# First block's token ids ahead of the other slots, and the rows' low part behind the first weights' low part, in a decoder layer with routed experts

## The chip, the cores and the metric

One core of one Trainium2 chip. The metric is the device time of one execution in microseconds (us); before, it is 670.03, the median of three runs (669.58 to 670.36).

## What is computed

One layer over 544 tokens of width 1024: 512 of a prompt and 32 new ones (8 sequences of 4). A token mixer (an HGRN2 recurrence beside a gated short convolution), a LayerNorm, then a mixture of 16 experts of which each token uses two, and a LayerNorm. The part that matters here:

```
def grouped_moe(x, w_router, router_bias, w_gate, w_up, w_down):
    xt = x.reshape(B * T, D)
    probs = jax.nn.softmax(xt @ w_router + router_bias, axis=-1)
...
    g_idx = lax.top_k(grp_score, 1)[1][:, 0]
    top_w, top_i = lax.top_k(jnp.where(emask, probs, -1.0), TOP_K)
    top_w = top_w / jnp.sum(top_w, axis=-1, keepdims=True)
    gates = jnp.sum(one_hot(top_i, N_EXPERTS) * top_w[..., None], axis=1)
    for e in range(N_EXPERTS):
        h = jax.nn.silu(xt @ w_gate[e]) * (xt @ w_up[e])
        y = y + gates[:, e:e + 1] * (h @ w_down[e])
```

The kernel computes only the chosen pairs of token and expert: it sorts tokens into blocks of 128 slots, one block for each expert (and up to 8 more for experts with over 128 tokens), gathers each block's rows and runs the block's expert on them.

## The kernel before

The program is written engine by engine; what stands first in an engine's list runs first, and engines wait for each other by semaphores. Each float32 factor is split into a high part (ScalarE, a rounding copy to fp32r) and a low part (VectorE, the difference), and a product is three matmuls: high by high, high by low, low by high. So every weight chunk and every gathered block passes ScalarE, then VectorE, then TensorE (PE).

**From router to first rows.** VectorE makes the softmax and the two choices of each token (lines 1321 to 1362). PE counts, with a triangle of ones, each token's rank inside its expert (lines 1890 to 1894, into `bank[4]`, semaphore `s_rk`). VectorE turns ranks into slots: block number and row in the block (lines 1367 to 1387), then into two tables of indicators, `row_hot` (which row of a block) and `in_blk` (which block, times the token's number), one half for first choices and one for second choices (lines 1389 to 1394, semaphore `s_hot`). PE multiplies them, twenty small matmuls of 24 columns (lines 1898 to 1905), and `bank[5]` holds the token's number for each of 128 rows and 24 blocks. VectorE copies it to the integer table `ids` (line 1396, semaphore `s_ids`). GpSimd (POOL) waits for that and issues the indirect DMAs `gather(0)` and `gather(1)` (lines 669 to 681) from the DRAM copy of the normed rows into `xg`.

**Fillers.** `keep_clock(n)` (line 1883) is n matmuls of 128 by 512 on old data, whose result nobody reads. Before, PE runs 16 ahead of the ranks, 12 behind them, and 28 behind the table.

**Block 0.** PE transposes the gathered rows (`x_turn`, line 1908, semaphore `m_t`), ScalarE makes the high part (`x_hi`, line 933), VectorE the low part (`x_lo`, line 1443, semaphore `m_tl`). `step(0, 0)` on PE then waits for `m_tl` and runs `gate_up` (line 1925) four times: gate's first and second half of K, then `x_turn` of block 1, then up's first and second half, 12 matmuls each. Each of the four waits for its weight chunk's low part, by the counter `m_lo`: the first three are `first_lo(0)` to `first_lo(2)` on VectorE (line 1430), the fourth is the first operation of VectorE's own `step(0, 0)` (`mlo`, line 1438). VectorE's list at this point, before:

```
            first_lo(0)
            first_lo(1)
            first_lo(2)
            x_lo(0, 0)
            overflow_table()
            order_slots()
            step(0, 0)
```

`overflow_table` and `order_slots` (lines 1398 to 1425) are small operations that prepare the blocks beyond 16 and the final gathering of outputs. Behind block 0 all blocks are alike: on PE the gates of block n, the transposes of block n-1's hidden part, its down products, and so on, to block 15.

**Weights.** SP loads chunks of 1 MB into a ring of eight places in `raw`. The first seven are loaded ahead. Block 1's up halves and block 2's first gate half wait for the first gather (line 559) and for `m_lo` of 1, 2 and 3; the eighth chunk waits for `m_t`, and each later one for the `m_lo` seven behind it.

Of the kernel before, what the change touches and what calls it, by code (L numbers as in the profile page):

```python
# [29 lines left out]
U32 = mybir.dt.uint32  # L30
ALU = mybir.AluOpType
# [3 lines left out]
P = 128  # L35
# [3 lines left out]
NS = DB * DS  # L39
T = SEQ + NS  # L40
HT = T // 2
NTT = (T + P - 1) // P
# [9 lines left out]
E, TOPG, FF = 16, 4, 512  # L52
# [3 lines left out]
NBLK = E + NOV  # L56
# [66 lines left out]
def build(nc, a):  # L123
# [5 lines left out]
    with ctx:  # L129
# [14 lines left out]
        def fa(off, n):  # L144
            return FA[:, off:off + n]
# [57 lines left out]
        def half(off, n):  # L203
            return fa(off, n // 2).bitcast(BF16)
# [5 lines left out]
        tri_h, ones_h, iota_h, choice = half(H0, P), half(H0 + 64, P), half(H0 + 128, P), half(H0 + 192, NTT * E + E)  # L210
        row = half(H0 + 256, 2 * NTT)
        xg = [fa(56 * K, D), fa(60 * K, D)]
        wr = fa(Z0, KT * E).rearrange("p (k e) -> p k e", k=KT)
# [394 lines left out]
        def _(pool):  # L608
# [60 lines left out]
            def gather(bi, par):  # L669


                pool.indirect_dma_start(  # L672
                    out=xg[par], out_offset=None, in_=x1_dram,
                    in_offset=bass.IndirectOffsetOnAxis(ap=ids[:, bi:bi + 1].bitcast(U32), axis=0)).then_inc(m_xg[par], 16)

            pool.wait_ge(s_x1s, 16 * NTT)
            pool.wait_ge(s_ids, 1)
            gather(0, 0)
            gather(1, 1)
            pool.wait_ge(m_t, 1)  # L680
# [360 lines left out]
        def _(dve):  # L1041
# [244 lines left out]
            nc.vector.tensor_copy(iota_h, const[:, C_IO:C_IO + P])  # L1286
            nc.vector.memset(choice[:, 4 * E:NE + E], 0.0)
            for tt in range(NTT):
                add_mix(0, tt)
                if tt == 1:  # L1290
                    lo(NCH + 2)
                if tt < H:
                    new_states(tt)
# [43 lines left out]
            def first_max(out, vals, mxv, order, n, top):  # L1337
# [24 lines left out]
            link(tt_(gw[:, NTT:2 * NTT], m2, tf[:, 8:8 + NTT], ALU.mult))  # L1362

            dve.wait_ge(s_rk, 1)
            in_tile, cnt = bank[4][:, 0:NE], bank[4][:, NE:NE + E]
            full = small[:, SM_BLK + 1:SM_BLK + NTT].unsqueeze(1).broadcast_to([P, E, 4])
            link(tt_(more, cnt.unsqueeze(2).broadcast_to([P, E, 4]), full, ALU.is_gt))
            link(nc.vector.tensor_reduce(nb[:, 1:1 + E], more, AX, ALU.add))
            link(nc.vector.tensor_tensor_scan(before, ones[:, 0:E], nb[:, 0:E], 0.0, ALU.mult, ALU.add))
            tt_(t3(base), in_tile.rearrange("p (t e) -> p t e", t=NTT),  # L1370
                small[:, SM_POS:SM_POS + E].unsqueeze(1).broadcast_to([P, NTT, E]), ALU.add)
# [17 lines left out]
            for n in range(2):  # L1389
# [4 lines left out]
                    row[:, sl].unsqueeze(2).broadcast_to([P, NTT, P]), ALU.is_equal).then_inc(s_hot, 1)  # L1394
            dve.wait_ge(s_tab, 1)
            nc.vector.tensor_copy(ids[:, :], bank[5][:, 0:NBLK]).then_inc(s_ids, 1)  # L1396
# [92 lines left out]

            first_lo(0)  # L1490
            first_lo(1)
            first_lo(2)
            x_lo(0, 0)
            overflow_table()
# [75 lines left out]
        def _(pe):  # L1570
# [323 lines left out]
            last.then_inc(s_rk, 1)  # L1894


            keep_clock(12)
            for n in range(2):
                pe.wait_ge(s_hot, n + 1)
# [80 lines left out]

            keep_clock(28)
            x_turn(0, 0)
# [85 lines left out]
```

## Time and profile before

| | us |
|---|---|
| three timed runs: median (lowest, highest) | 670.03 (669.58, 670.36) |
| span of the profiled execution, first to last instruction | 668.1 |
| what lies around the span, by the median | 1.9 |
| PE busy in the span | 638.2 (96%) |
| VectorE (DVE) busy | 514.8 (77%) |
| ScalarE (ACT) busy | 351.1 (53%) |
| GpSimd (POOL) busy | 150.5 (23%) |

The profiled execution's own time is given as its span; times of the parts are counted from the span's start. The routing lies at 322 to 336 us, block 0 begins at 345 us, and blocks 0 to 15 fill most of the rest. A row of a timeline gives start, duration, engine, line and operation, the names of what is written and read, and in brackets how long the engine had been idle and who ended that. "PEclk" is the granted clock of TensorE as a share of full speed: 1.00 is 2.4 GHz, 0.50 is 1.2 GHz. The end of a matmul is modelled, and a row of several merges them.

### The profile page before, as it was taken

The page shows a single profiled execution, that of the slowest core. Times are in us where ns is not written, and L with a number is a line of the kernel's source. Part 1 is how long each engine was busy: PE and PEld are TensorE (multiplying, and loading weights), DVE is VectorE, ACT ScalarE, POOL GpSimd, SP SyncE. Part 2 cuts the span into 40 slices and gives each one's busy share as a digit, 9 for nine tenths or more (in the row PEclk, how much of TensorE's full clock was granted, in tenths as well). Part 3 has the DMA queues.
Part 4 walks back from the last instruction along what each step waited for, and adds up shares of the span by engine and source line. Part 5 has one row for each costly group of instructions (what it writes and reads, how often), then busy time and mean ns, then how long its engine had stood idle before and what let it go on. Part 6 is the DMA issues. An engine that isn't in the chain of part 4 may idle for free.

```text
span 668.1 us, 9642 instructions
## 1 busy us (share of the span) xinstructions
PE 638.2 (96%) x3813; PEld 543.2 (81%) x3813; DVE 514.8 (77%) x599; ACT 351.1 (53%) x353; POOL 150.5 (23%) x81
## 2 busy tenths in 40 slices
PE   8999999988999999999789999999999999999894
PEld 5999899988998896588668888888888888888651
DVE  4325446699767586877669999999999999999787
ACT  4538423322226252003307787777777777777733
POOL 0000504422312521300031211112212222200657
PEclk9999999999999999999779999999999999999997
DMA  8982112111611224098257999999999999998453
GB/s 282 379 303 64 64 64 64 64 64 64 189 64 64 86 82 137 13 340 340 72 216 297 393 378 410 421 404 409 412 410 416 395 419 406 419 408 323 134 168 134
DMA packets 48994, 163.16 MB, mean 244 GB/s; under 512 B 4342, under 2 KB 23626, under 8 KB 36668
## 3 DMA queue, kind: packets, MB, share of 16 engines
q1 hardware_dynamic: 42092, 137.22, 54.0%
q0 software_dynamic: 6864, 25.43, 10.2%
q8 instruction: 25, 0.41, 0.3%
q14 instruction: 13, 0.11, 0.0%
HBM read 142.67 MB, written 19.96 MB: 243 GB/s over the span
## 4 chain that ended last, share of the span: by engine, by line
PE 88%; DVE 7%; ACT 2%; POOL 1%; issue 1%; DMA 1%; SPq 0%; DVEq 0%
PE bank L1925 27%; PE bank L1937 13%; PE bank L1650 7%; PE bank L1651 7%; PE bank L1807 5%; PE bank L1643 5%; PE bank L1687 4%; PE bank L1915 2%; PE bank L1842 1%; PE bank L1887 1%; PE bank L2029 1%; PE bank L1947 1%; PE bank L1817 1%; PE bank L2041 1%; PE bank L1614 1%; PE bank L1615 1%
## 5 line engine op out<-in xcount | busy, mean ns | idle before, releaser
L1438 DVE TENSOR_TENSOR RA<-FA,RA 128x2048 fp32r<-128x2048 f32 x93 | 212.8, 2289 | 20.7 <-ACT RA L928 20.1
L928 ACT ACTIVATE RA<-FA 128x2048 fp32r<-128x2048 f32 x93 | 179.0, 1925 | 43.1 <-PE bank L1925 27.1
L1925 PE MATMUL bank<-RA 128*128 128x512 f32 x768 | 186.1, 398 | 2.0 <-DVE RA L1443 2.0
L1925 PEld LDWEIGHTS bank<-RA 128*128 128x128 f32 x768 | 142.2, 190 | 33.0 <-issue 2.3
L1650 PE MATMUL bank<-RA 128*128 128x272 f32 x432 | 109.1, 290 | 0.0
L1651 PE MATMUL bank<-RA 128*128 128x272 f32 x432 | 108.5, 288 | 0.0
L1937 PE MATMUL bank<-RA 128*128 128x512 f32 x384 | 89.9, 390 | 1.4 <-DVE RA L1448 1.4
L1937 PEld LDWEIGHTS bank<-RA 128*128 128x128 f32 x384 | 72.0, 188 | 16.5 <-DVE RA L1448 1.6
L1650 PEld LDWEIGHTS bank<-RA 128*128 128x128 f32 x432 | 81.5, 189 | 0.2 <-issue 0.2
L1651 PEld LDWEIGHTS bank<-RA 128*128 128x128 f32 x432 | 81.4, 188 | 0.0
L1072 DVE TENSOR_TENSOR RA<-FA,RA 128x2048 fp32r<-128x2048 f32 (+1 forms) x18 | 48.6, 2698 | 26.9 <-ACT RA L775 26.6
L775 ACT ACTIVATE RA<-FA 128x2048 fp32r<-128x2048 f32 (+1 forms) x18 | 33.6, 1868 | 50.4 <-PE bank L1651 26.7
L672 POOL DMA_INDIRECT FA<-x_by_token,ids x16 | 40.7, 2545 | 78.0 <-DVE ids L1396 59.5
L689 POOL DMA_DIRECT2D y_by_slot<-FA x14 | 8.1, 578 | 209.0 <-DVE FA L1455 209.0
L1807 PE MATMUL bank<-RA 128*128 128x512 f32 x192 | 46.9, 398 | 0.0
L1643 PE MATMUL bank<-RA 128*128 128x256 f32 x384 | 46.9, 282 | 0.0
L1643 PEld LDWEIGHTS bank<-RA 128*128 128x128 f32 x384 | 46.0, 188 | 0.8 <-issue 0.4
L1807 PEld LDWEIGHTS bank<-RA 128*128 128x128 f32 x192 | 35.5, 188 | 10.2 <-issue 2.3
L625 POOL TENSOR_TENSOR FA<-FA 128x1024 f32<-128x1024 f32 (+1 forms) x7 | 16.6, 2368 | 109.4 <-PE bank L1687 66.0
L825 ACT ACTIVATE FA<-FA 128x2048 f32<-128x2048 f32 (+1 forms) x7 | 13.6, 1947 | 49.4 <-POOL FA L626 49.4
L1687 PE MATMUL bank<-FA 128*128 128x128 f32 x256 | 30.7, 277 | 3.9 <-DVE FA L1135 3.9
L1687 PEld LDWEIGHTS bank<-FA 128*128 128x128 f32 x256 | 29.4, 192 | 4.4 <-DVE FA L1135 4.3
(271 smaller groups left out, 795.6 us busy)
## 6 DMA issues: line engine op xcount, KB each, us to landing
FA<-w_up SPq DMA_DIRECT2D x32, 1024.0 KB, 7.4
FA<-w_gate SPq DMA_DIRECT2D x32, 1024.0 KB, 7.1
FA<-w_down SPq DMA_DIRECT2D x32, 1024.0 KB, 7.8
FA<-w_in SPq DMA_DIRECT2D x13, 1024.0 KB, 5.1
y_by_slot<-FA POOLq DMA_DIRECT2D x14, 512.0 KB, 7.4
y_by_slot<-FA POOLq DMA_DIRECT2D x1, 5120.0 KB, 21.0
FA<-w_out SPq DMA_DIRECT2D x4, 1024.0 KB, 5.0
FA<-x_prompt SPq DMA_DIRECT2D x8, 256.0 KB, 5.4
```

Source lines behind the costliest of these rows:

```text
L672: pool.indirect_dma_start(out=xg[par], out_offset=None, in_=x1_dram, in_offset=bass.IndirectOffsetOnAxis(ap=ids[:, bi:bi + 1].bitcast(U32) ...
L775: nc.scalar.activation(split[o % 2][0][:, cs], raw[o % 3][:, cs], ACT.Copy).then_inc(s_hi, 1)
L928: nc.scalar.activation(split[split_slot(bi, j)][0], raw[place], ACT.Copy).then_inc(m_hi, 1)
L1072: tt_(split[o % 2][1][:, cs], raw[o % 3][:, cs], f(split[o % 2][0][:, cs]), ALU.subtract).then_inc(s_lo, 1)
L1438: tt_(sl[1], raw[place], f(sl[0]), ALU.subtract).then_inc(m_lo, 1)
L1643: last = mm(pb[:, 0:CW], xT[x_][:, kt, tok(j)], w_[:, kt, :], start=(kt == 0 and i == 0), stop=(kt == KT - 1 and i == 2))
L1650: mm(pb[:, 0:HT], lhs, xT[x_][:, kt, 0:HT], start=first, stop=end)
L1651: last = mm(ps[:, 0:HT], lhs, xT[x_][:, kt, HT:T], start=first, stop=end)
L1687: last = mm(bank[4 + p % 3][:, cols], lf[:, h, cols], rf[:, h, cols], start=True, stop=True)
L1807: last = mm(w_bank(half, tt)[0:rows, :], xT[x_][:, k0 + kt, tok(tt)], w_[:, kt, :], start=(conv and kt == 0 and i == 0), stop=(not conv an ...
L1925: last = mm(out[:, :], xgT[par][x_][:, kt, :], w[w_][:, t, :], start=(kt == 0 and i == 0), stop=(kt == KT - 1 and i == 2))
L1937: last = mm(bank[5 + g][:, :], hT[x_][:, kt, :], w[w_][:, t, 512 * g:512 * g + 512], start=(kt == 0 and i == 0), stop=(kt == 3 and i == 2))
```

## The change

Two parts. First, the token ids of block 0 (which belongs to expert 0) are worked out ahead of the others, from the ranks in expert 0's columns alone. A key per token is its rank, plus 256 where the token didn't choose expert 0 (`not_first`, `first_key`), so that only tokens of block 0 match a row. One comparison fills the first half of `row_hot`, ten matmuls of one column make the table's column for block 0, and VectorE copies it to `first_ids`. `gather(0)` uses these; the full table follows as before, and `gather(1)` waits for it. PE's 12 fillers behind the ranks become 5 ahead of the new matmuls and 10 behind them; the 28 behind the full table become 12. Second, VectorE's `x_lo(0, 0)` moves from behind `first_lo(2)` to behind `first_lo(0)`.

```
--- before.py
+++ after.py
@@ -209,6 +209,8 @@
         H0 = Z0 + 1024 + KT * NS
         tri_h, ones_h, iota_h, choice = half(H0, P), half(H0 + 64, P), half(H0 + 128, P), half(H0 + 192, NTT * E + E)
         row = half(H0 + 256, 2 * NTT)
+        first_key, token_h = half(H0 + 192 + 48, NTT + 1), half(H0 + 192 + 51, NTT + 1)
+        first_ids = itab[:, 15:16]
         xg = [fa(56 * K, D), fa(60 * K, D)]
         wr = fa(Z0, KT * E).rearrange("p (k e) -> p k e", k=KT)
         silu_g, hbuf = fa(64 * K, 512), fa(66 * K, 512)
@@ -668,14 +670,16 @@
 
             def gather(bi, par):
 
+                index = first_ids if isinstance(bi, int) and bi == 0 else ids[:, bi:bi + 1]
 
                 pool.indirect_dma_start(
                     out=xg[par], out_offset=None, in_=x1_dram,
-                    in_offset=bass.IndirectOffsetOnAxis(ap=ids[:, bi:bi + 1].bitcast(U32), axis=0)).then_inc(m_xg[par], 16)
+                    in_offset=bass.IndirectOffsetOnAxis(ap=index.bitcast(U32), axis=0)).then_inc(m_xg[par], 16)
 
             pool.wait_ge(s_x1s, 16 * NTT)
             pool.wait_ge(s_ids, 1)
             gather(0, 0)
+            pool.wait_ge(s_ids, 2)
             gather(1, 1)
             pool.wait_ge(m_t, 1)
             gather(2, 0)
@@ -1285,6 +1289,8 @@
             nc.vector.tensor_copy(ones_h, ones)
             nc.vector.tensor_copy(iota_h, const[:, C_IO:C_IO + P])
             nc.vector.memset(choice[:, 4 * E:NE + E], 0.0)
+            nc.vector.tensor_copy(token_h[:, 0:1], small[:, SM_TOK:SM_TOK + 1])
+            nc.vector.tensor_copy(token_h[:, 1:1 + NTT], small[:, SM_BLK:SM_BLK + NTT])
             for tt in range(NTT):
                 add_mix(0, tt)
                 if tt == 1:
@@ -1361,12 +1367,20 @@
             tt_(gw[:, 0:NTT], m1, tf[:, 8:8 + NTT], ALU.mult)
             link(tt_(gw[:, NTT:2 * NTT], m2, tf[:, 8:8 + NTT], ALU.mult))
 
+            not_first = tf[:, 8:8 + NTT]
+            link(ts_(not_first, choice[:, 0:NE:E], -2.0 * P, 2.0 * P, ALU.mult, ALU.add))
+
             dve.wait_ge(s_rk, 1)
             in_tile, cnt = bank[4][:, 0:NE], bank[4][:, NE:NE + E]
+            link(tt_(first_key[:, 0:NTT], in_tile[:, 0:NE:E], not_first, ALU.add))
+            tt_(row_hot[:, 0:NTT], iota_h.unsqueeze(1).broadcast_to([P, NTT, P]),
+                first_key[:, 0:NTT].unsqueeze(2).broadcast_to([P, NTT, P]), ALU.is_equal).then_inc(s_hot, 1)
             full = small[:, SM_BLK + 1:SM_BLK + NTT].unsqueeze(1).broadcast_to([P, E, 4])
             link(tt_(more, cnt.unsqueeze(2).broadcast_to([P, E, 4]), full, ALU.is_gt))
             link(nc.vector.tensor_reduce(nb[:, 1:1 + E], more, AX, ALU.add))
             link(nc.vector.tensor_tensor_scan(before, ones[:, 0:E], nb[:, 0:E], 0.0, ALU.mult, ALU.add))
+            dve.wait_ge(s_tab, 1)
+            nc.vector.tensor_copy(first_ids, bank[5][:, NBLK:NBLK + 1]).then_inc(s_ids, 1)
             tt_(t3(base), in_tile.rearrange("p (t e) -> p t e", t=NTT),
                 small[:, SM_POS:SM_POS + E].unsqueeze(1).broadcast_to([P, NTT, E]), ALU.add)
             link(stt(tmp, before, -1.0, small[:, SM_LEFT:SM_LEFT + E], ALU.add, ALU.add))
@@ -1392,7 +1406,7 @@
                 stt(in_blk[:, sl, 1, :], off_blk[:, sl], 0.0, tile_ids, ALU.is_equal, ALU.mult)
                 tt_(row_hot[:, sl], iota_h.unsqueeze(1).broadcast_to([P, NTT, P]),
                     row[:, sl].unsqueeze(2).broadcast_to([P, NTT, P]), ALU.is_equal).then_inc(s_hot, 1)
-            dve.wait_ge(s_tab, 1)
+            dve.wait_ge(s_tab, 2)
             nc.vector.tensor_copy(ids[:, :], bank[5][:, 0:NBLK]).then_inc(s_ids, 1)
 
             def overflow_table():
@@ -1488,9 +1502,9 @@
                     hidden(bi)
 
             first_lo(0)
+            x_lo(0, 0)
             first_lo(1)
             first_lo(2)
-            x_lo(0, 0)
             overflow_table()
             order_slots()
             step(0, 0)
@@ -1893,10 +1907,18 @@
                 last = mm(bank[4][:, j * E:NE + E], ones_h, choice[:, 0:NE + E - j * E], start=False, stop=(j == NTT))
             last.then_inc(s_rk, 1)
 
-
-            keep_clock(12)
+            keep_clock(5)
+            pe.wait_ge(s_hot, 1)
+            for tt in range(NTT):
+                rows = P if tt < 4 else NS
+                for w, column in enumerate((0, 1 + tt)):
+                    last = mm(bank[5][:, NBLK:NBLK + 1], row_hot[0:rows, tt, :], token_h[0:rows, column:column + 1],
+                              start=(tt == 0 and w == 0), stop=(tt == NTT - 1 and w == 1))
+            last.then_inc(s_tab, 1)
+
+            keep_clock(10)
             for n in range(2):
-                pe.wait_ge(s_hot, n + 1)
+                pe.wait_ge(s_hot, n + 2)
                 for tt in range(NTT):
                     rows, i = P if tt < 4 else NS, n * NTT + tt
                     for w in range(2):
@@ -1978,7 +2000,7 @@
                     last = tr(bank[7][:, c0:c0 + rows], g_tok[0:rows, tt, :], ident[0:rows, 0:rows])
                 last.then_inc(s_gtt, 1)
 
-            keep_clock(28)
+            keep_clock(12)
             x_turn(0, 0)
             step(0, 0)
             pe.wait_ge(s_sort, 2)

```

VectorE, from the gates of the two choices (line 1362; `bank` is PSUM, `FA` the big float32 tile) to the first slot arithmetic. Before:

```order
L1362 TENSOR_TENSOR FA<-FA 128x5
L1367 TENSOR_TENSOR FA<-bank,FA 128x64
L1368 TENSOR_REDUCE FA<-FA 128x16
L1369 SCALAR_TENSOR_TENSOR FA<-FA 128x16
L1370 TENSOR_TENSOR FA<-bank,FA 128x80
```

After the change:

```order
L1368 TENSOR_TENSOR FA<-FA 128x5
L1371 TENSOR_SCALAR FA<-FA 128x5
L1375 TENSOR_TENSOR FA<-bank,FA 128x5
L1376 TENSOR_TENSOR FA<-FA 128x640
L1379 TENSOR_TENSOR FA<-bank,FA 128x64
L1380 TENSOR_REDUCE FA<-FA 128x16
L1381 SCALAR_TENSOR_TENSOR FA<-FA 128x16
L1383 CAST itab<-bank 128x1
L1384 TENSOR_TENSOR FA<-bank,FA 128x80
```

Three operations stand ahead of the counting of blocks now, and the copy of the first ids (to `itab`) behind its scan (TENSOR_TENSOR_SCAN is printed as SCALAR_TENSOR_TENSOR).

VectorE, from the copy of the full id table to the overflow table (`RA` holds the split parts; 128x2048 is a weight chunk's low part, 128x512 a half of the rows' low part). Before:

```order
L1396 CAST ids<-bank 128x24
L1430 TENSOR_TENSOR RA<-FA,RA 128x2048 x3
L1443 TENSOR_TENSOR RA<-bank,RA 128x512 x2
L1399 TENSOR_TENSOR FA<-FA 128x16
L1400 COPY FA<-FA 128x1
```

After the change:

```order
L1410 CAST ids<-bank 128x24
L1444 TENSOR_TENSOR RA<-FA,RA 128x2048
L1457 TENSOR_TENSOR RA<-bank,RA 128x512 x2
L1444 TENSOR_TENSOR RA<-FA,RA 128x2048 x2
L1413 TENSOR_TENSOR FA<-FA 128x16
L1414 COPY FA<-FA 128x1
```

The rows' low part has moved ahead of the second and third weight chunk.

PE, from the last matmul of the ranks to the gates of block 0 (128x512 ahead of the transposes, which are 128x128, are fillers; line 1925 before and 1947 after are gate matmuls). Before:

```order
L1893 MATMUL bank<-FA 128x16
L1887 MATMUL bank<-RA 128x512 x12
L1903 MATMUL bank<-FA 128x24 x20
L1887 MATMUL bank<-RA 128x512 x28
L1915 MATMUL bank<-FA 128x128 x8
L1925 MATMUL bank<-RA 128x512 x24
```

After the change:

```order
L1907 MATMUL bank<-FA 128x16
L1901 MATMUL bank<-RA 128x512 x5
L1915 MATMUL bank<-FA 128x1 x10
L1901 MATMUL bank<-RA 128x512 x10
L1925 MATMUL bank<-FA 128x24 x20
L1901 MATMUL bank<-RA 128x512 x12
L1937 MATMUL bank<-FA 128x128 x8
L1947 MATMUL bank<-RA 128x512 x24
```

Ten one-column matmuls are new, and the fillers are 5, 10 and 12 where they were 12 and 28.

## Rows read from the trace of the kernel before

**Rows 1.** The page, first part: busy us, share of span, instructions, by engine.
```profile
PE 638.2 (96%) x3813; PEld 543.2 (81%) x3813; DVE 514.8 (77%) x599; ACT 351.1 (53%) x353; POOL 150.5 (23%) x81
```

**Rows 2.** Waits of PE, 348.5 to 630 us: total, times, longest us.
```profile
PE bank L1925 <- DVE RA L1443: 2.0, 1, 2.0
```

**Rows 3.** Chain that ended last, 310 to 375 us: start us, us, what.
```profile
336.17 9.34 PE bank L1887 x28
345.51 0.97 PE bank L1915 x8
...
347.14 1.30 DVE RA L1443 x2
...
348.48 7.34 PE bank L1925 x24
355.82 0.95 PE bank L1915 x8
356.77 5.49 PE bank L1925 x24
362.27 0.44 PE bank L1978 x4
362.70 2.75 PE bank L1925 x12
```

**Rows 4.** Timeline of VectorE, 340.8 to 349 us: start, us, engine, line, what [idle before].
```profile
338.51 4.49 DVE L1430 TENSOR_TENSOR RA<-FA,RA 128x2048 fp32r<-128x2048 f32 x2
347.14 1.29 DVE L1443 TENSOR_TENSOR RA<-bank,RA 128x512 fp32r<-128x512 f32 x2 [4.14 <-ACT RA L933]
348.34 0.17 DVE L1399 TENSOR_TENSOR FA<-FA 128x16 f32<-128x16 f32 x1
```

**Rows 5.** Timeline of VectorE, 354.9 to 364 us.
```profile
356.46 4.69 DVE L1438 TENSOR_TENSOR RA<-FA,RA 128x2048 fp32r<-128x2048 f32 x2
361.07 1.28 DVE L1443 TENSOR_TENSOR RA<-bank,RA 128x512 fp32r<-128x512 f32 x2
```

**Rows 6.** Timeline of VectorE, 328.9 to 338.4 us.
```profile
329.49 0.23 DVE L1367 TENSOR_TENSOR FA<-bank,FA 128x64 f32<-128x64 f32 x1
...
331.86 0.17 DVE L1382 CAST slot_i<-FA 128x10 int32<-128x10 f32 x1
332.07 0.17 DVE L1383 TENSOR_SCALAR ids<-slot_i 128x10 int32<-128x10 int32 x1
...
333.58 0.81 DVE L1393 TENSOR_TENSOR FA<-FA 128x640 bf16<-128x640 bf16 x1
334.31 0.33 DVE L1391 TENSOR_SCALAR FA<-FA 128x120 bf16<-128x120 f32 x1
...
336.21 0.18 DVE L1396 CAST ids<-bank 128x24 int32<-128x24 f32 x1 [0.64 <-PE bank L1903]
336.31 2.28 DVE L1430 TENSOR_TENSOR RA<-FA,RA 128x2048 fp32r<-128x2048 f32 x1
```

**Rows 7.** Timeline of GpSimd (POOL), 330 to 358 us.
```profile
337.23 2.27 POOL L672 DMA_INDIRECT FA<-x_by_token,ids  x1 [59.53 <-DVE ids L1396]
```

**Rows 8.** DMA issues, 332 to 339 us: the median us to landing stands last.
```profile
FA<-x_by_token,ids POOLq DMA_INDIRECT x1, 5.5
```

**Rows 9.** Timeline of VectorE, 256 to 264 us.
```profile
263.42 0.69 DVE L1265 SCALAR_TENSOR_TENSOR FA<-FA,bank 128x512 f32<-128x512 f32 x1 [3.60 <-PE bank L1807]
```

**Rows 10.** Timeline of PE, 328.9 to 336.2 us.
```profile
329.14 3.01 PE L1887 MATMUL bank<-RA 128*128 128x512 f32 x12
334.45 0.50 PE L1903 MATMUL bank<-FA 128*128 128x24 bf16 x10 [2.30 <-DVE FA L1393]
```

**Rows 11.** Stretches of PE: window, us, busy (count), granted clock (PEclk), DMA share, GB/s.
```profile
332.00:335.00 3.00, 0.65 (x11) 1.00 0.00 0
335.00:342.00 7.00, 6.37 (x24) 0.51 0.22 73
...
348.50:352.20 3.70, 3.70 (x9) 0.54 1.01 418
```

More of the change, by code:

```diff
@@ L211, in build @@
         row = half(H0 + 256, 2 * NTT)
+        first_key, token_h = half(H0 + 192 + 48, NTT + 1), half(H0 + 192 + 51, NTT + 1)
+        first_ids = itab[:, 15:16]
         xg = [fa(56 * K, D), fa(60 * K, D)]
@@ L669, in gather @@
             def gather(bi, par):
+                index = first_ids if isinstance(bi, int) and bi == 0 else ids[:, bi:bi + 1]
                 pool.indirect_dma_start(
                     out=xg[par], out_offset=None, in_=x1_dram,
-                    in_offset=bass.IndirectOffsetOnAxis(ap=ids[:, bi:bi + 1].bitcast(U32), axis=0)).then_inc(m_xg[par], 16)
+                    in_offset=bass.IndirectOffsetOnAxis(ap=index.bitcast(U32), axis=0)).then_inc(m_xg[par], 16)
             pool.wait_ge(s_x1s, 16 * NTT)
@@ L678, in _ @@
             gather(0, 0)
+            pool.wait_ge(s_ids, 2)
             gather(1, 1)
@@ L1287, in _ @@
             nc.vector.memset(choice[:, 4 * E:NE + E], 0.0)
+            nc.vector.tensor_copy(token_h[:, 0:1], small[:, SM_TOK:SM_TOK + 1])
+            nc.vector.tensor_copy(token_h[:, 1:1 + NTT], small[:, SM_BLK:SM_BLK + NTT])
             for tt in range(NTT):
@@ L1362, in _ @@
             link(tt_(gw[:, NTT:2 * NTT], m2, tf[:, 8:8 + NTT], ALU.mult))
+            not_first = tf[:, 8:8 + NTT]
+            link(ts_(not_first, choice[:, 0:NE:E], -2.0 * P, 2.0 * P, ALU.mult, ALU.add))
             dve.wait_ge(s_rk, 1)
             in_tile, cnt = bank[4][:, 0:NE], bank[4][:, NE:NE + E]
+            link(tt_(first_key[:, 0:NTT], in_tile[:, 0:NE:E], not_first, ALU.add))
+            tt_(row_hot[:, 0:NTT], iota_h.unsqueeze(1).broadcast_to([P, NTT, P]),
+                first_key[:, 0:NTT].unsqueeze(2).broadcast_to([P, NTT, P]), ALU.is_equal).then_inc(s_hot, 1)
             full = small[:, SM_BLK + 1:SM_BLK + NTT].unsqueeze(1).broadcast_to([P, E, 4])
@@ L1369, in _ @@
             link(nc.vector.tensor_tensor_scan(before, ones[:, 0:E], nb[:, 0:E], 0.0, ALU.mult, ALU.add))
+            dve.wait_ge(s_tab, 1)
+            nc.vector.tensor_copy(first_ids, bank[5][:, NBLK:NBLK + 1]).then_inc(s_ids, 1)
             tt_(t3(base), in_tile.rearrange("p (t e) -> p t e", t=NTT),
@@ L1394, in _ @@
                     row[:, sl].unsqueeze(2).broadcast_to([P, NTT, P]), ALU.is_equal).then_inc(s_hot, 1)
-            dve.wait_ge(s_tab, 1)
+            dve.wait_ge(s_tab, 2)
             nc.vector.tensor_copy(ids[:, :], bank[5][:, 0:NBLK]).then_inc(s_ids, 1)
@@ L1490, in _ @@
             first_lo(0)
+            x_lo(0, 0)
             first_lo(1)
             first_lo(2)
-            x_lo(0, 0)
             overflow_table()
@@ L1894, in _ @@
             last.then_inc(s_rk, 1)
-            keep_clock(12)
+            keep_clock(5)
+            pe.wait_ge(s_hot, 1)
+            for tt in range(NTT):
+                rows = P if tt < 4 else NS
+                for w, column in enumerate((0, 1 + tt)):
+                    last = mm(bank[5][:, NBLK:NBLK + 1], row_hot[0:rows, tt, :], token_h[0:rows, column:column + 1],
+                              start=(tt == 0 and w == 0), stop=(tt == NTT - 1 and w == 1))
+            last.then_inc(s_tab, 1)
+            keep_clock(10)
             for n in range(2):
-                pe.wait_ge(s_hot, n + 1)
+                pe.wait_ge(s_hot, n + 2)
                 for tt in range(NTT):
@@ L1979, in turn_gates @@
                 last.then_inc(s_gtt, 1)
-            keep_clock(28)
+            keep_clock(12)
             x_turn(0, 0)
```

## The prediction

> **What bounds the kernel now.** I read the busy times first: TensorE (PE) is busy 96% of the span, no other engine comes near [rows 1]. The waits then say that this busy time is also the path: from the first matmul of block 0 to the last of block 15, PE waited 2.0 us in all, in one place, on line 1443, VectorE's low part of the first gathered rows [rows 2]. So from 348.5 us on, whatever moves PE's start, or makes a new wait for it, moves the end by as much. The change works just ahead of that point, so I followed the chain of waits there [rows 3]. It runs: token table, 28 filler matmuls of keep_clock, eight transposes of the rows of block 0, ScalarE's and VectorE's parts of them, 24 gate matmuls, eight transposes, 24 up matmuls, four transposes of gates, block 1.
>
> Two things in this stretch bind almost together, and the reader should see both. The visible one is PE: it is at the gates of block 1 in 362.70 [rows 3]. The other is VectorE (DVE). From 347.14 on it has no gap: rows' low part, about 8.1 us of small operations from 348.34 to 356.46 (the overflow table and the ordering of slots), two weight halves, the rows of block 1 from 361.07 to 362.35 [rows 4, 5]. The second half of block 0's up matmuls needs the first of those two weight halves, ready at 356.46 + 2.3 = 358.8 us. PE came to it at 356.77 + 5.49 / 2 = 359.5. **PE's slack against VectorE is 0.7 us there**, and 0.3 us at block 1's rows (362.35 against 362.70).
>
> The gather is not the bound. It is issued at 337.23, 0.84 us after the ids' end (336.21 + 0.18), and lands 5.5 us later, at 342.7 [rows 6 to 8]. PE is in filler matmuls until 345.5 [rows 3]. VectorE waits 4.14 us for the rows, to 347.14 [rows 4].
>
> **The change, part by part.** Times are those of the profiled execution: span 668.1 us, with 1.9 us around it against the median of 670.03.
>
> *Two small casts ahead of the mixer's sums* cost nothing: right behind them VectorE waits 3.60 us for matmuls [rows 9]. If that gap were gone, they would cost some 0.2 us.
>
> *The early ids.* VectorE gains two chained 5-column operations, at 0.21 us each (the step from line 1382 to line 1383), one comparison of 640 columns, 0.73 us (line 1393 to the next line 1391), and one copy, 0.10 us (line 1396 to line 1430) [rows 6]. Everything behind on VectorE is **1.25 us later**, the whole id table too. The comparison ends at 329.49 + 0.42 + 0.81 = 330.72; ten matmuls by the row of the table's ten, 0.50 us [rows 10], give 331.3; three small operations stand ahead of the copy, so the first ids are there at about 331.6, not 336.4. With 0.84 and 5.5 us as now, the rows land at 337.95, 4.8 us earlier.
>
> *PE's fillers.* 12 become 5 + 10 around the first table; these stand in PE's idle time (2.30 us before the next table's half [rows 10]) and cost nothing. The 28 become 12. They start 1.25 us later, at 337.42. Twelve matmuls of that size at the high clock take 2.75 us (the chain's last row [rows 3]). At the low clock it is more: of the 24 instructions in 335 to 342, at granted clock 0.51, ten are the table's, and 14 fillers fill 336.17 to 342, 0.42 us each [rows 3, 11]; twelve that are wholly low take 5.0. The fillers end between 340.2 and 342.4, against 345.51. Both ends are behind the landing, so the gather hides. The clock is the unknown. In the present run it fell at about 335 us, after 3 us in which PE was busy 0.65 us, and came back at about 342 [rows 11]. In the changed kernel the pause between long matmuls is 333.6 to 337.4, about as long as the present one of 332.2 to 336.1, but later. I can exclude neither end and take half the price, 341.3.
>
> *VectorE's order.* Rows' low part starts 1.63 us after the fillers' end, as now (345.51 to 347.14): 343.0. That is after the first weights' low part (336.31 + 1.25 + 2.20 = 339.8), so VectorE still idles, 3.2 us instead of 4.14. **And now two weights' low parts, 4.49 us [rows 4], stand behind the rows, where they stood in the gap before.** The chain from the rows' start to the weight half that the last up matmuls need is 1.20 + 4.49 + 8.12 + 2.3 = 16.1 us, it was 11.6. It ends at 359.0, against 358.8; with the bounds, 357.9 to 360.1. VectorE's rows come 4.1 us sooner and its weight half no sooner at all.
>
> *What PE does with its lead.* Its gates start 2.97 us after the fillers (345.51 to 348.48), at 344.3; 24 gates take 5.5 to 7.3, transposes 0.95, twelve up matmuls 2.75: it stands before the second half of the up matmuls at about 354.4, and waits until 359.0, some 4.6 us (3.7 to 5.6, by how much of the gates is low). This wait is new, and on the only path there is. Behind it on PE are twelve up matmuls and 0.44 us of gate transposes, then block 1. What does the clock do in such a wait? The nearest row is the present wait of 2.0 us with 1.0 us of transposes ahead: 0.54 granted in the 3.7 us behind it [rows 11]. So I take the twelve up matmuls as low: 5.0 us; high would be 2.75.
>
> *Sum.* Wait over at 359.0; that, 0.2 to fill PE (between nothing and one low matmul's 0.42), 5.0 and 0.44 give block 1 at 364.7, against 362.70: **+2.0 us**. Fillers wholly high: 363.5, +0.8. Fillers wholly low: 365.7, +3.0. The casts, the fillers in idle time and the earlier gather add 0. The loads of block 1's weights wait for the weights' low parts, the second and third of which end at about 346.5 and 348.7, not 340.8 and 343.0; they are wanted first in block 1's second half, after 365, 15 us later, so they hide. The second gather moves from behind the first to behind the id table, 338.5 against 339.8, and hides too. From block 1 on nothing waits that could give the 2.0 us back [rows 2]. 670.0 + 2.0 = 672.0.
>
> The Trainium skill, "TensorE: Matmul & The Clock Gate", section "The HAM clock gate", says that the place where the clock changes inside a stretch of matmuls differs between runs of one and the same kernel. By the row alone the sum is one number; by that rule the median of the runs before may hold executions with less low clock than the profiled one, and the sum would be up to 4.4 us (rival 3). The runs before lie within 0.8 us of each other, which speaks neither way.
>
> **The rivals.**
> 1. *The clock stays high in the new wait, or PE waits without harm.* Then VectorE alone sets block 1: rows of block 1 end at 357.9 + 2.3 + 1.28 = 361.5 with the fillers high, against 362.35: -0.9 us, 669.1. For it: the early filler matmuls fill much of the pause that made the clock fall. Against: a wait more than twice as long as the one which cost the clock at 348.5.
> 2. *The other side: VectorE's gap closes.* It decides whether the rows' high part is there when the first weights' low part ends, at 339.8. Then VectorE goes on without a gap, and 1.25 us of new work stands against 4.14 us of idle: -2.9 us, 667.1. For it: the rows land at 337.95. Against: twelve fillers from 337.42 last to 340.2 at least, and 1.63 us follow; it needs them to be 2 us shorter than any row allows.
> 3. *The clock's place differs between executions.* With the fillers and the up matmuls low after the change (+3.0), and half of the present fillers' loss absent in the median run before (9.34 us against 28 / 12 x 2.75 = 6.4, half of it 1.4): +4.4, 674.4. For it: the change puts two long waits where there was one. Against: the three runs lie within 0.8 us.
> 4. *The change doesn't bring the rows early.* If GpSimd's issue, now beside VectorE's small operations, or the first use of the new ids takes the gain away, the rows land at 342.7 as now; the rows' low part starts at about 344.4, weight half 360.5: +3.4, 673.4. Against: the first gather was written beside VectorE's subtractions without showing it.
>
> **How the numbers follow.** The forecast of 672.0 has 0.60 (its own range 670.8 to 673.0), rival 1 has 0.17, rival 2 0.06, rival 3 0.10, rival 4 0.07. About 0.2%, 1.3 us, is what a measurement of this kernel can tell from no change: 668.7 to 671.4. Faster is rival 2 and a little of rival 1's low side: 0.08. Same is the rest of rival 1 and the low quarter of the forecast: 0.30. Slower is the rest of the forecast, rivals 3 and 4: 0.62. The range from 669.1 to 674.0 holds rival 1 and 4, the forecast and part of rival 3; rival 2 and the far side of rival 3 are left out.
>
> **What would show it.** The first gather's issue at about 332.5 and no wait of PE for it; the rows' low part at 342 to 344 with VectorE idle 2 to 4.5 us ahead of it; two weight halves right behind; a new PE wait of 3.7 to 5.6 us on VectorE's weight half (line 1438's in the old numbering) in the middle of block 0's up matmuls, which is the step that carries the sign; granted clock near 0.5 after it; block 1's gates 0.8 to 3.0 us later than 362.7. The prediction is wrong if that wait is absent or under 2 us, if the clock stays at 1.0 through it, or if later blocks win time back.

## The result and the profile after

The changed kernel is slower: 674.29 us, the median of four runs (672.78 to 675.19), against 669.81 for the four runs of the kernel before beside them (669.24 to 670.36). The ratio is 1.0056, with an interval of 1.0035 to 1.0077: some 3.75 us more (0.0056 x 670), between 2.3 and 5.2. A later timing of nine runs gave the same ratio, 1.0056 (1.0034 to 1.0079). On the 670.03 of the forecast that is 673.8 us; 672.0 was forecast.

The profiled execution took 674.97 us; its span is 673.1. The first part of its page answers to [rows 1]:

```profile
span 673.1 us, 9643 instructions
...
PE 640.7 (95%) x3810; PEld 544.6 (81%) x3810; DVE 516.2 (77%) x605; ACT 351.4 (52%) x353; POOL 147.6 (22%) x81
```

PE is still the bound. It is busy 2.5 us longer although it runs three matmuls fewer (13 fillers less, ten one-column matmuls more), but the change does not explain that. Up to VectorE's 128x64 choice operation, ahead of the change, PE is busy 3.15 us longer over the same 2358 matmuls (320.10 against 316.95; a later execution of the same changed kernel, e9, has 316.97); behind it, 0.65 us less (320.64 against 321.29): by PE's timelines the fillers there take 3.8 us less and block 0's up matmuls 2.8 us more. The waits of PE, as in [rows 2]:

```profile
PE bank L1947 <- DVE RA L1452: 3.7, 1, 3.7
PE bank L1947 <- DVE RA L1457: 2.0, 1, 2.0
```

The second is the wait of before, for the rows' low part. The first is new: the second half of block 0's up matmuls waits for a weight's low part. The place is seen in PE's timeline, 336 to 376 us:

```profile
340.02 4.61 PE L1901 MATMUL bank<-RA 128*128 128x512 f32 x12
344.46 1.12 PE L1937 MATMUL bank<-FA 128*128 128x128 f32 x8
347.59 7.27 PE L1947 MATMUL bank<-RA 128*128 128x512 f32 x24 [2.01 <-DVE RA L1457]
354.70 1.12 PE L1937 MATMUL bank<-FA 128*128 128x128 f32 x8
355.57 3.01 PE L1947 MATMUL bank<-RA 128*128 128x512 f32 x12
362.31 5.49 PE L1947 MATMUL bank<-RA 128*128 128x512 f32 x12 [3.72 <-DVE RA L1452]
367.59 0.79 PE L2000 MATMUL bank<-FA 128*128 128x128 f32 x4
368.14 3.00 PE L1947 MATMUL bank<-RA 128*128 128x512 f32 x12
```

The two groups of twelve up matmuls are the same work: 3.01 us ahead of the wait, 5.49 behind it. The granted clock of these stretches (window, us, PE busy, PEclk, DMA share, GB/s) says why, full speed ahead and half behind:

```profile
355.50:358.60 3.10, 3.08 (x15) 1.00 1.02 428
362.30:367.80 5.50, 5.50 (x13) 0.50 0.80 286
```

VectorE's timeline over the same stretch:

```profile
331.20 0.23 DVE L1362 TENSOR_TENSOR FA<-FA 128x64 bf16<-128x64 f32 x1
...
333.99 0.16 DVE L1383 CAST itab<-bank 128x1 int32<-128x1 f32 x1
...
340.13 0.18 DVE L1410 CAST ids<-bank 128x24 int32<-128x24 f32 x1 [0.60 <-PE bank L1925]
340.23 2.28 DVE L1444 TENSOR_TENSOR RA<-FA,RA 128x2048 fp32r<-128x2048 f32 x1
346.25 1.29 DVE L1457 TENSOR_TENSOR RA<-bank,RA 128x512 fp32r<-128x512 f32 x2 [3.74 <-ACT RA L937]
347.45 4.48 DVE L1444 TENSOR_TENSOR RA<-FA,RA 128x2048 fp32r<-128x2048 f32 x2
351.86 0.17 DVE L1413 TENSOR_TENSOR FA<-FA 128x16 f32<-128x16 f32 x1
...
358.68 1.37 DVE L1437 TENSOR_SCALAR FA<-FA 128x128 f32<-128x128 f32 x5
359.97 4.49 DVE L1452 TENSOR_TENSOR RA<-FA,RA 128x2048 fp32r<-128x2048 f32 x2
```

VectorE idles 3.74 us ahead of the rows and then has no gap from 346.25 to 362.3: rows, two weights' low parts (4.48 us, which filled part of the gap before [rows 4]), the small operations, and at last the weight half that PE waits for. The chain that ended last had PE's gates, transposes and up matmuls here [rows 3]; it now takes the way over VectorE:

```profile
340.09 4.54 PE bank L1901 x12
344.63 0.97 PE bank L1937 x8
...
346.25 1.29 DVE RA L1457 x2
347.54 4.40 DVE RA L1444 x2
...
360.05 2.21 DVE RA L1452
362.31 5.49 PE bank L1947 x12
367.79 0.59 PE bank L2000 x4
368.38 2.75 PE bank L1947 x12
```

**One correction before the numbers are compared.** Routing, which the change leaves alone (but for two small casts) up to VectorE's operation that writes the 128x64 choices, ends 2.61 us later in this execution: that operation starts at 331.20, and in before, by VectorE's timeline of that execution, at 328.59:

```profile
328.59 0.22 DVE L1356 TENSOR_TENSOR FA<-FA 128x64 bf16<-128x64 f32 x1
```

So below, **distances are counted from the choice operation**. Block 1's gates stand 36.94 us behind it (368.14 - 331.20), before 33.87 (362.46 - 328.59, the start in PE's timeline): **3.07 us more in this place**. To the transposes of block 15's rows, in PE's timelines, it is 281.8 against 278.8, still 3.0; to the end of the span 341.9 against 339.5, 2.4 us more. The gather did come early, by GpSimd's timeline:

```profile
334.98 1.04 POOL L675 DMA_INDIRECT FA<-x_by_token,itab  x1 [54.90 <-DVE itab L1383]
```

It lands 4.2 us after that issue, 8.0 us behind the choice operation instead of 14.1.

### The profile page after: what moved, and what is told of

Its sections match the earlier page's. It is cut to its first block, busy times and chain, and to the rows that moved or that the text cites. A ratio compares the mean times of both kernels' runs of the same rounds, so it can differ in the third digit from the quotient of the medians.

```text
span 673.1 us, 9643 instructions
## 1 busy us (share of the span) xinstructions
PE 640.7 (95%) x3810; PEld 544.6 (81%) x3810; DVE 516.2 (77%) x605; ACT 351.4 (52%) x353; POOL 147.6 (22%) x81
## 4 chain that ended last, share of the span: by engine, by line
PE 77%; DVE 10%; POOL 3%; issue 3%; ACT 3%; DMA 2%; SPq 1%; POOLq 0%; DVEq 0%
PE bank L1947 23%; PE bank L1959 11%; PE bank L1664 7%; PE bank L1665 7%; PE bank L1821 5%; PE bank L1657 5%; PE bank L1701 4%; PE bank L1937 2%; POOL FA L704 2%; PE bank L1856 1%; DMA FA<-x_prompt 1%; PE bank L1831 1%; PE bank L1969 1%; DMA FA<-y_by_slot,slot_i 1%; PE bank L1628 1%
## 5 line engine op out<-in xcount | busy, mean ns | idle before, releaser
L1664 PE MATMUL bank<-RA 128*128 128x272 f32 x432 | 110.4, 292 | 0.0
L1665 PE MATMUL bank<-RA 128*128 128x272 f32 x432 | 109.6, 290 | 0.0
L675 POOL DMA_INDIRECT FA<-x_by_token,ids x15 | 37.8, 2520 | 20.1 <-PE bank L1937 11.8
```

What stands on the lines that cost most here:

```text
L675: pool.indirect_dma_start(out=xg[par], out_offset=None, in_=x1_dram, in_offset=bass.IndirectOffsetOnAxis(ap=index.bitcast(U32), axis=0)).t ...
L1664: mm(pb[:, 0:HT], lhs, xT[x_][:, kt, 0:HT], start=first, stop=end)
L1665: last = mm(ps[:, 0:HT], lhs, xT[x_][:, kt, HT:T], start=first, stop=end)
```

## The experiments

**Theory:** the early ids and fewer fillers do no harm; the harm is the two weights' low parts that now stand behind the rows, which delay the weight half for the up matmuls, and the wait for it costs the clock. **Rivals:** the early ids or the missing fillers do the harm; or the order does, but by something other than those weights.

| kernel | runs | median us | ratio to before (interval) | block 1 behind the choice operation, us |
|---|---|---|---|---|
| before (beside each) | 4 to 31 | 669.8 to 670.5 | 1 | 33.87 |
| changed | 4 | 674.29 | 1.0056 (1.0035 to 1.0077) | 36.94 |
| e1, old order | 12 | 667.94 | 0.9963 (0.9948 to 0.9979) | 30.74 |
| e2, order alone | 6 | 677.69 | 1.0102 (1.0070 to 1.0134) | 40.20 |
| e3, fillers in the wait | 12 | 672.93 | 1.0033 (1.0015 to 1.0051) | 34.51 |
| e4, overflow table spread | 12 | 668.45 | 0.9969 (0.9945 to 0.9994) | 30.37 |
| e5, fewer fillers alone | 12 | 668.66 | 0.9987 (0.9964 to 1.0009) | 31.25 |
| e6, spread, 4 fillers | 8 | 667.33 | 0.9953 (0.9938 to 0.9969) | 28.46 |
| e7, early ids, 28 fillers | 12 | 671.25 | 1.0018 (1.0001 to 1.0035) | 33.77 |
| e8, fewer fillers, spread | 12 | 669.73 | 1.0004 (0.9985 to 1.0024) | 29.74 |
| e9, changed kernel again | 9 | 673.42 | 1.0056 (1.0034 to 1.0079) | 37.07 |
| e10, one weight behind | 12 | 670.89 | 1.0018 (1.0002 to 1.0033) | 33.63 |

### The two parts apart: e1 and e2

e1 is the changed kernel with VectorE's old order; e2 is the kernel before with the new order alone.

```
e1, against the changed kernel
             first_lo(0)
-            x_lo(0, 0)
             first_lo(1)
             first_lo(2)
+            x_lo(0, 0)

e2, against the kernel before
             first_lo(0)
+            x_lo(0, 0)
             first_lo(1)
             first_lo(2)
-            x_lo(0, 0)
```

> The changed kernel (early ids, fillers 5, 10 and 12) with VectorE's old order: first weights' low parts 1, 2, 3, then the rows' low part. Theory (the harm is the two weight halves put behind the rows, which makes PE wait in the middle of block 0's up matmuls and lets the clock fall): VectorE has the three weights done about 8.1 us after the ids, the rows are there by then, so VectorE's gap closes; the weight half for the last up matmuls is ready some 2.9 us earlier than before, PE doesn't wait for it, block 1's gates start 31 us after the last choice of experts (line 1356's old operation) against 34.1 before and 37.2 after the change: 2 to 3 us faster than the kernel before, about 667. Rival 'the early ids or the fewer fillers are the harm': still 2 to 4.5 us slower than before. Rival 'only the place of the clock's low stretches, which differs by execution': no difference from the changed kernel.

> The kernel before with nothing but the rows' low part moved behind the first weights' low part. Theory: rows arrive as late as before, VectorE idles as long, and two weight halves (4.49 us) stand behind the rows: the weight half for the last up matmuls ends at about 363.2 instead of 358.8, PE stands before it from about 359.4, waits some 3.8 us, and runs the twelve matmuls at the low clock: 4 us (clock stays high) to 6.5 us (clock falls) slower than before. Rival 'the order is harmless, the early ids or the fillers are the harm': within 1.3 us of the kernel before.

In e1's timeline VectorE runs from the weights to the rows without a gap:

```profile
338.52 6.68 DVE L1444 TENSOR_TENSOR RA<-FA,RA 128x2048 fp32r<-128x2048 f32 x3
345.12 1.28 DVE L1457 TENSOR_TENSOR RA<-bank,RA 128x512 fp32r<-128x512 f32 x2
```

In PE's timeline of e1 the wait is down to 0.86 us (none was expected), and the twelve matmuls behind it take 3.02:

```profile
356.79 3.02 PE L1947 MATMUL bank<-RA 128*128 128x512 f32 x12 [0.86 <-DVE RA L1452]
```

VectorE's timeline of e2 has 8.24 us of idle time ahead of the rows, with two weights still to do:

```profile
348.90 0.69 DVE L1443 TENSOR_TENSOR RA<-bank,RA 128x512 fp32r<-128x512 f32 x1 [8.24 <-ACT RA L933]
```

And PE's timeline of e2 has the wait and the slow matmuls of the changed kernel:

```profile
364.96 5.49 PE L1925 MATMUL bank<-RA 128*128 128x512 f32 x12 [3.63 <-DVE RA L1438]
```

Early ids with fewer fillers gain 2.5 us (0.0037 x 670); the order alone costs 6.8 (6.3 at block 1), a little more than the 4 to 6.5 expected. The sum, +4.3, is within the interval of what both do together, 3.75. The order is the harm, and the first part pays for a third of it.

### The wait's clock: e3

```
@@ gate_up of block 0, between up's first and second half
+                if first:
+                    keep_clock(14, 4)
```

Fourteen fillers go into a PSUM bank that is free there (`keep_clock` gets the bank's number).

> The changed kernel with 14 filler matmuls (into bank 4) between the first and the second half of block 0's up matmuls, where PE waits 3.7 us. It adds 3.2 us of PE work at the high clock inside the wait. Theory (the wait costs once as a wait and once more through the clock): the twelve up matmuls behind the wait take 2.8 to 3 us instead of 5.5, the wait itself stays: block 1's gates start about 34.5 us after the last choice of experts instead of 37.2, 2.5 us less than the changed kernel, so +0.2 to +2 us against the kernel before. Rival 'the wait alone is the cost, the low clock after it would come anyway': no difference from the changed kernel, +2.5 to +5. Rival 'the fillers only queue ahead of the real work': slower than the changed kernel by up to 2 us.

PE's timeline of e3 from the first half's end on:

```profile
355.83 3.33 PE L1901 MATMUL bank<-RA 128*128 128x512 f32 x14
359.71 3.02 PE L1947 MATMUL bank<-RA 128*128 128x512 f32 x12 [0.54 <-DVE RA L1452]
```

The weight half is ready as late as in the changed kernel, 31.11 us behind the choice operation in both, but PE is busy until just before, and the up matmuls behind take 3.02 us, not 5.49. Block 1 comes 2.43 us sooner than in the changed kernel: that part of its price was the clock, and 0.6 us against before is left for the wait itself. The timed gain is smaller than the profile's (ratio 1.0033 against 1.0056, with intervals that overlap), so of the clock's part the profile alone is clear. By the timing e3 is still 2.2 us slower than before (0.0033 x 670), just above the 0.2 to 2 expected.

### The chain's length: e4

```
-            overflow_table()
+            pieces = overflow_table()
@@ in VectorE's steps of blocks 1 and 2, after each operation
+                    piece(bi)
```

The 20 small operations of the overflow table leave the stretch ahead of the weight half, as a generator whose pieces run in blocks 1 and 2. VectorE's new order stays.

> The changed kernel, rows' low part ahead of the second and third weight as in the change, but the overflow table (about 4.2 us of small VectorE operations between the weights' low parts and the weight half that PE waits for) taken out of that place and spread in pieces over VectorE's list of blocks 1 and 2. Theory: the weight half is ready 4.2 us sooner, PE's wait of 3.7 us is gone and the clock doesn't fall; block 1's gates start about 31 us after the last choice instead of 37.2; of these 6 us up to 1 us is given back in blocks 1 and 2, where VectorE has about 2 us of idle per block: 1 to 3 us faster than the kernel before. Rival 'the early ids or the fewer fillers are the harm': still slower than before by 2 us or more. Rival 'blocks 1 and 2 have no room on VectorE': the wait goes, but block 1 to 2 get longer by 4 us: about the changed kernel's time less 2 us.

VectorE's timeline of e4 at the rows' low part:

```profile
346.40 1.29 DVE L1465 TENSOR_TENSOR RA<-bank,RA 128x512 fp32r<-128x512 f32 x2 [3.72 <-ACT RA L937]
```

PE's timeline of e4 at the up matmuls:

```profile
355.81 5.74 PE L1961 MATMUL bank<-RA 128*128 128x512 f32 x24
```

VectorE idles as long ahead of the rows as in the changed kernel, yet all 24 up matmuls run as one group without a wait. With 4.2 us less (351.86 to 356.03 in the changed kernel) between the rows and the weight half the same order gains: the order does its harm through what stands between.

### A dose: e10

```
             first_lo(0)
+            first_lo(1)
             x_lo(0, 0)
-            first_lo(1)
             first_lo(2)
```

> The changed kernel with one weight's low part, not two, behind the rows' low part: VectorE's order is weight 0, weight 1, rows, weight 2. Theory (what is put behind the rows is paid one for one in TensorE's wait ahead of the second half of the up matmuls): weight 1 fits into the 3.74 us for which VectorE idles ahead of the rows, so the rows' low part stays at 15.0 to 15.1 us behind the choice operation with 1.5 us of idle time, the next weights' half comes 2.24 us sooner than in the changed kernel, and TensorE's wait falls from 3.7 us to 1.2 to 1.9 us. Block 1's gates 31.8 us behind the choice operation if the clock holds, 34.7 us if it falls (e1: 30.74, changed kernel: 36.94, before: 33.87); ratio 0.997 to 1.001. Rival (the order costs by something other than the weights behind the rows): wait of 3 us or more, ratio above 1.003.

VectorE's timeline of e10 at the rows' low part:

```profile
344.39 1.29 DVE L1457 TENSOR_TENSOR RA<-bank,RA 128x512 fp32r<-128x512 f32 x2 [1.46 <-ACT RA L937]
```

PE's timeline of e10, gates and the up matmuls' second half:

```profile
345.74 5.76 PE L1947 MATMUL bank<-RA 128*128 128x512 f32 x24 [2.01 <-DVE RA L1457]
...
358.25 4.60 PE L1947 MATMUL bank<-RA 128*128 128x512 f32 x12 [3.04 <-DVE RA L1452]
```

VectorE's side came as expected: idle time 1.46 us, and the weight half ready 28.83 us behind the choice operation, 2.28 sooner than in the changed kernel (31.11 in either of its profiles). The wait missed: 3.04 us, not 1.2 to 1.9, which is the rival's figure; the ratio, 1.0018, lies between the theory's and the rival's. The cause is PE's side: its gates took 5.76 us at full clock, 7.27 in the changed kernel, so PE came to the wait 1.6 us sooner and stood longer for the same end.

Both kernels have the same wait of 2.01 us ahead of the gates. Over all profiles it was followed by slow gates (7.27 to 7.37 us) in eight, and by gates at full clock (5.74 to 5.76) in e7, e8 and e10; in e1 a wait of 2.80 was followed by 5.75. So the length of that wait does not settle the clock behind it; what settles it was not found. Ahead of the up matmuls' second half the runs are of one kind: waits of 3.63 to 3.72 us gave 5.49, 3.04 gave 4.60, and 0.54 to 0.86 gave 3.02 to 3.05.

The length of a wait is a poor measure here; the time at which the weight half is ready is the one to compare. Block 1 follows it: weight half and block 1 at 27.34 and 30.74 in e1, 28.83 and 33.63 in e10, 31.11 and 36.94 in the changed kernel; the steps in block 1 are larger, since the clock behind the wait differs too (twelve up matmuls 3.02, 4.60, 5.49 us).

### The size: e9

The changed kernel again, with no edit.

> The changed kernel itself, unchanged, in more executions: it settles the size. Its profiled execution put block 1's gates 36.94 us behind VectorE's 128x64 choice operation, where before has 33.87: 3.1 us more; the first timing, of four executions each, says 3.75 us more, with an interval of 2.3 to 5.2 us. Theory (the wait at low clock is the whole price, and the rest is from executions that differ upstream): 2.4 to 3.4 us more than before, ratio 1.0036 to 1.0051. Rival (a second cost that the profile doesn't show): 4 us or more, ratio 1.006 or above. Second rival (the forecast's own size): 2.0 us, ratio 1.003.

The choice operation in VectorE's timeline of e9:

```profile
328.64 0.23 DVE L1362 TENSOR_TENSOR FA<-FA 128x64 bf16<-128x64 f32 x1
```

The up matmuls' second half in PE's timeline of e9:

```profile
359.75 5.49 PE L1947 MATMUL bank<-RA 128*128 128x512 f32 x12 [3.66 <-DVE RA L1452]
```

This execution's routing ends when before's does, 328.64 against 328.59, and block 1 is 3.2 us later, the end of the span 3.0 (671.1 against 668.1). The timing is again 3.75 us, interval 2.3 to 5.3. It leaves out the forecast's 2.0; 3.1 and 4 both lie in it. The profiles thus account for 3 us, and whether the other 0.7 is a cost or chance stays open.

### What the early ids are worth: e5, e7, e6, e8

e5 is the kernel before with 14 fillers for 28. e7 is e1 with 28. e6 is e4 with 4 fillers for 12. e8 is e5 with the overflow table spread as in e4.

```
e5 and e8, against the kernel before
-            keep_clock(28)
+            keep_clock(14)
e7, against e1
-            keep_clock(12)
+            keep_clock(28)
e6, against e4
-            keep_clock(12)
+            keep_clock(4)
```

> The kernel before, with 14 fillers instead of 28 behind the table of ids and nothing else changed: no early ids, the old order on VectorE. Distances are from VectorE's 128x64 choice operation. In before the first rows landed about 14.1 us behind it, and the rows' low part started 18.55 us behind it, at the fillers' end. Theory (the gain seen in e1 is only that the fillers end sooner, and half of it needs no early ids): the fillers end at the gather's landing, the rows' low part starts 15.5 to 16.0 us behind the choice operation, block 1's gates 31.0 to 31.4 us behind it (before 33.87), so 2 to 3.5 us less than before, ratio 0.995 to 0.997. Rival (the early ids give e1's gain): block 1 no earlier than 33 us behind the choice operation, ratio above 0.9985.

> The changed kernel with the old order on VectorE (as in e1) and the 28 fillers of the kernel before: the early ids alone. Theory (the early rows are worth nothing while the fillers end behind them): the rows' low part starts at the fillers' end, 19.5 to 20 us behind the choice operation (before 18.55), block 1's gates about 35 us behind it (before 33.87); 0.5 to 2 us more than before, ratio 1.001 to 1.003. Rival (the early ids gain by themselves): faster than before, ratio below 0.999.

> The changed kernel with the overflow's table spread over blocks 1 and 2 (as in e4), and 4 fillers in place of 12 behind the table of ids, so that TensorE takes the first rows as soon as they land. Theory: the fillers no longer hold the early rows back; the rows' low part starts about 12.3 us behind the choice operation (e4: 16.9), block 1's gates 28 to 29 us behind it (e4: 30.37, before 33.87), 4 to 6 us less than before, ratio 0.991 to 0.994. Rival: TensorE has a pause while it waits for the rows, its granted clock stays low over block 0's gates or the up matmuls, and block 1's gates come at 30 us or later, ratio 0.996 or above.

> The kernel before with 14 fillers instead of 28 and the overflow's table spread over blocks 1 and 2; no early ids, the old order on VectorE. Theory: the rows' low part at 15.5 to 16 us behind the choice operation as in e5; VectorE reaches the weights' half with some us to spare, so block 1's gates come 30 to 31.4 us behind the choice operation, ratio 0.994 to 0.997; what the overflow's pieces cost in blocks 1 and 2 may show there as short waits of TensorE. Rival: the spread pieces give back in blocks 1 and 2 what is won, ratio 0.998 or above.

e7: early ids behind long fillers gain nothing that shows; the ratio is that of the theory, 1.0018, though block 1 came 0.1 us sooner than before in the profile, not the 1 us later that was expected: the 28 fillers took 8.19 us in its chain, and 9.34 before [rows 3].

e5: the profile does what the theory said without any early ids, block 1 at 31.25, since PE now waits for the gather itself, by its timeline:

```profile
343.64 1.23 PE L1915 MATMUL bank<-FA 128*128 128x128 f32 x8 [1.49 <-DMA FA<-x_by_token,ids]
```

But the twelve runs, 667.7 to 674.6, don't show it: the ratio, 0.9987, is on the rival's side, and its interval holds 1. Whether e1's gain needs the early ids is not settled.

e6: the rows' low part starts 13.1 us behind the choice operation (expected 12.3), block 1 at 28.46, as the theory had it. The time, 3.15 us less (0.0047 x 670), is under the theory's 4 to 6. In the profile 5.4 us are won at block 1 and 3.6 at the end of the span: the stretch of blocks 1 to 3, where VectorE has the overflow's pieces, takes 1.0 us more than before, and the stretch behind the blocks 0.8. The waits of PE from 372 to 415 us show one in e6, where before has none:

```profile
PE bank L1983 <- DVE FA L1485: 0.3, 1, 0.3
```

e8: the profiled execution is 2.7 us shorter from the choice operation to the end, but it is the fastest of its twelve runs; the ratio is 1.0004, on the rival's side. The 1.0 us of blocks 1 to 3 is lost in its profile as well; the rest of the gap between profile and timing is open. e6 and e8 ran side by side, and their intervals don't overlap: early rows, used at once and with the chain cut short, gain where a late gather with the chain cut short doesn't. (They differ in order and fillers too.)

**Three versions beat the kernel before and the changed one:** e6, 0.9953 (0.9938 to 0.9969); e1, the changed kernel with one line put back, 0.9963 (0.9948 to 0.9979); and e4, 0.9969 (0.9945 to 0.9994). Their intervals overlap, so they are not ranked.

## Why the prediction came out as it did

**Direction and mechanism held.** The step that was to carry the sign was the new wait of PE, ahead of the second half of block 0's up matmuls, on VectorE's weight half: forecast 3.7 to 5.6 us, measured 3.72 and 3.66, with clock 0.50 behind it. It is at the short end because PE's gates were slow (7.27 of the 5.5 to 7.3 allowed) and the fillers ended late. e1, e2 and e4 show that the weights behind the rows make it, and e3 that the clock adds to it.

The low clock was right on a weak reason. The forecast took it from the 2.0 us wait ahead of the gates, and that wait cost the clock in eight profiles but not in e7, e8 and e10. Nor did that row show twelve matmuls wholly low: 24 gates lost some 1.8 us there (7.34 against 5.5).

**The size was too small.** Forecast +2.0 with bounds of 0.8 and 3.0; the profiles say +3.07 and +3.2, the timing +3.75. The 673.8 is also outside the forecast's own range, 670.8 to 673.0; the wider one, to 674.0, holds it because it was drawn for rivals 3 and 4 as well, so that part is luck. Term by term, with the profiled execution's times less 2.61 us:

- *Early ids.* VectorE's table of ids 1.25 us later: measured 1.31 (8.93 against 7.62 behind the choice operation). First issue at about 332.5: 332.37. Landing at 337.95: 336.57, because the gather took 4.2 us, not the 5.5 of before. This changed nothing, as the fillers ended later still.
- *Fillers.* Taken at half the price of a low clock, with their end at 341.3; they were low for most of their time (0.57 granted in 340.6 to 344.6; 4.54 us in all) and ended at 342.02. **This is the first mis-sized term**: the two ends were 340.2 and 342.4, and nothing in the rows chose the middle.
- *Weight half.* Forecast 359.0, measured 359.65, by the fillers' 0.7 us. The chain behind the rows' start, 16.1 us, measured 16.0 (346.25 to 362.26).
- *Twelve up matmuls.* Forecast 5.0 as low, measured 5.48. **This is the second**: 5.0 was scaled from fillers at 0.42 us each; here a matmul took 0.46, at a granted clock of 0.50.
- *Filling PE and gate transposes.* 0.2 and 0.44 forecast, 0.05 and 0.59 measured.

Together 359.65 + 0.05 + 5.48 + 0.59 = 365.77, where 364.7 was forecast and 365.7 was the bound for fillers wholly low.

**What was costed at nothing.** The casts, the fillers in idle time and the later second gather: PE has no wait for a gather in block 0 or 1, and the only waits from 348 to 630 us are the two shown. From block 1 to block 15 nothing was won back (3.07 us more at the one, 3.0 at the other); to the end the profiled execution loses 2.4 us and e9's 3.0.

**The rivals.** Rival 1 (the clock stays high in the wait) fell by the 0.50; e3 had it high, with PE kept busy in the wait. Rival 2 (VectorE's gap closes) fell: VectorE idles 3.74 us. But its mechanism is real, and e1 shows it by the other way, with the weights in the gap. Rival 4 fell by the issue at 334.98. Rival 3 (the clock's place differs between executions, +4.4) is partly borne out: its first part, fillers and up matmuls low for +3.0, is what the profiles show; its second, that half of the present fillers' loss was absent in the median run before, was not shown. The argument against it was that three runs lay within 0.8 us (of which the prediction also says that it speaks neither way); 31 later runs of the kernel before lie between 668.31 and 674.51. The profile shows one difference of the clock between executions, of another stretch: at 149.9 to 153.3 us, long ahead of the change, the granted clock was, by the stretches of PE in the changed kernel's execution,

```profile
149.90:153.30 3.40, 3.40 (x19) 0.55 0.00 0
```

and in that of e9, the same kernel, it was 1.00, as in before's:

```profile
149.90:153.30 3.40, 3.40 (x30) 1.00 0.00 0
```

The Trainium skill, "TensorE: Matmul & The Clock Gate", section "The HAM clock gate", says that the place where the clock changes differs between runs of the same kernel; these two traces of the changed kernel agree, with 0.55 and 1.00 granted in the same 3.4 us. Of the 2.61 us by which the changed kernel's profile is behind before's at the choice operation, 0.9 is there ahead of this stretch (149.79 against 148.88, PE's first 128x272 matmul) and 2.3 behind it (163.56 against 161.22, VectorE). How much of the 0.7 us between profile and timing is of that kind was not shown.

## What to carry to other kernels

An operation that is moved ahead pushes back all that it passes: follow each passed operation to the engine that waits for it, and compare when that is ready, not how much sooner the moved one is. Early data paid here where the fillers ahead of its use were cut too (e1, e6), and not behind all 28 (e7): cut these first, and then move the data. Where the matmuls behind a wait may run at the low clock, price both together and give both prices: behind waits of 3.0 us and more all four profiles had it, behind 2.0 us eight of eleven.

## What was not expected of the hardware

- The first gather, issued a stretch ahead of the second, took 4.2 us to land and held GpSimd 1.04 us; issued with the second right behind it, 5.5 and 2.27 us (before; 5.4 and 2.27 in e5). The cause was not tried.
- One kernel's executions spread by 6 us (before: 668.31 to 674.51 in one set of 31), and routing that no edit touched, but for the two casts, ended between 328.59 and 331.37 us in the twelve profiles. A single profile's span is therefore no measure of 2 or 3 us; a distance inside the stretch is a better one, and even that misled in e8.
